# Hybrid block pair: the gated recurrence's keys, queries, level products and outputs rearranged over the engines

**Profiler page.** The page is one execution under the profiler, slowest core; times in us unless marked ns, Lnnn a source line. Parts: engine busy times, 40 slices in busy tenths (PEclk is TensorE's granted clock), DMA queues, the critical chain, the costliest instruction groups (busy, mean ns, idle before and its releaser), DMA issues.

```text
span 3642.6 us, 44305 instructions
## 1 busy us (share of the span) xinstructions
PE 3416.5 (94%) x18382; PEld 1920.0 (53%) x18382; DVE 1187.3 (33%) x2655; ACT 910.0 (25%) x1709; POOL 204.5 (6%) x226
## 2 busy tenths in 40 slices
PE   8999999999999999998999988979989999787999
PEld 4554555654554555654756776533335656653333
DVE  1224540022234640022443486120002434663011
ACT  1344220111344220114234231121113224211110
POOL 0000000000000000000000251010000000420000
PEclk9999999999999999999999999989999999888999
DMA  4221262311221362302101001169972110013897
GB/s 153 93 72 56 98 256 87 105 46 64 70 76 58 109 239 92 104 26 100 36 30 41 1 2 47 52 251 364 348 262 106 41 41 18 1 47 139 346 409 312
DMA packets 120118, 436.80 MB, mean 120 GB/s; under 512 B 13152, under 2 KB 15328, under 8 KB 119280
## 3 DMA queue, kind: packets, MB, share of 16 engines
q1 hardware_dynamic: 112896, 406.66, 30.3%
q0 software_dynamic: 7024, 27.30, 2.2%
HBM read 421.29 MB, written 12.62 MB: 119 GB/s over the span
## 4 chain that ended last, share of the span: by engine, by line
PE 85%; DVE 6%; DMA 4%; ACT 3%; issue 2%; POOL 0%; SPq 0%; DVEq 0%; ACTq 0%; POOLq 0%
PE bank L1680 82%; DMA ring<-in_stream 2%; PE bank L1795 1%; PE bank L770 0%; DMA h_sb<-in_stream 0%; ACT work L2042 0%; DVE h_sb L2363 0%; DVE work L1395 0%; DVE work L2200 0%; DVE work L2202 0%; DVE work L1463 0%; DMA work<-in_stream 0%; DVE small L1462 0%; PE bank L1867 0%; DMA work<-tokens,slot_tok 0%
## 5 line engine op out<-in xcount | busy, mean ns | idle before, releaser
L1680 PE MATMUL bank<-h_sb,ring 128*128 128x512 f32 (+2 forms) x3200 | 1249.1, 547 | 26.2 <-ACT h_sb L1001 8.2
L1680 PEld LDWEIGHTS bank<-h_sb,ring 128*128 128x128 f32 (+1 forms) x3200 | 590.6, 190 | 582.3 <-issue 539.0
L1680 PE MATMUL bank<-y_sb,ring 128*128 128x512 f32 (+1 forms) x1152 | 474.1, 573 | 9.7 <-DVEq L218 9.7
L1680 PEld LDWEIGHTS bank<-y_sb,ring 128*128 128x128 f32 x1152 | 219.1, 191 | 259.7 <-issue 245.1
L2002 ACT ACTIVATE work<-bank 128x512 f32<-128x512 f32 (+1 forms) x256 | 129.7, 516 | 754.6 <-PE bank L1680 650.4
L1680 PE MATMUL bank<-work 128*64 128x128 f32 (+6 forms) x1952 | 284.7, 345 | 15.2 <-ACT work L2042 4.2
L1680 PE MATMUL bank<-ring,h_sb 128*128 128x128 f32 (+2 forms) x2144 | 286.4, 313 | 1.4 <-ACT work L1116 0.7
L1680 PEld LDWEIGHTS bank<-ring,h_sb 128*128 128x128 f32 (+2 forms) x2144 | 232.4, 186 | 43.9 <-issue 40.7
L1680 PEld LDWEIGHTS bank<-work 64*128 64x128 f32 (+2 forms) x1952 | 179.5, 171 | 101.9 <-issue 66.0
L1680 PE MATMUL bank<-ring,work 128*64 128x512 f32 (+1 forms) x800 | 212.3, 602 | 3.2 <-DMA ring<-in_stream 3.2
L1680 PE MATMUL bank<-y_sb,work 128*64 128x128 f32 (+2 forms) x920 | 170.8, 437 | 0.7 <-DMA work<-in_stream 0.3
(11 more groups left out here) (304 smaller groups left out, 3420.4 us busy)
## 6 DMA issues: line engine op xcount, KB each, us to landing
ring<-in_stream SPq DMA_DIRECT2D x578, 512.0 KB, 5.0
y_sb<-in_stream SPq DMA_DIRECT2D x110, 512.0 KB, 8.1
h_sb<-in_stream SPq DMA_DIRECT2D x40, 512.0 KB, 14.8
work<-in_stream SPq DMA_DIRECT2D x20, 512.0 KB, 15.2
work<-in_bias SPq DMA_DIRECT2D x2, 2688.0 KB, 9.2
tokens<-work POOLq DMA_DIRECT2D x10, 512.0 KB, 4.4
work<-forget POOLq DMA_DIRECT2D x2, 1536.0 KB, 7.0
x_sb<-in_xT SPq DMA_DIRECT2D x4, 512.0 KB, 5.9
```

Of the source, the lines that this page charges most:

```text
L1680: return nc.tensor.matmul(o, a, b, start=first, stop=last, skip_group_check=True)
```

**Timings so far.**

- time, median of 3 runs (lowest to highest): 3647.05 us (3642.81 to 3648.89)
- span of the profiled execution: 3642.6 us
- TensorE busy: 3416.5 us (94%), 18382 matmul instructions
- VectorE, ScalarE, GpSimd busy: 1187.3, 910.0, 204.5 us
- chain that ended last, by engine: TensorE 85%, VectorE 6%, DMA 4%, ScalarE 3%
- recurrence of layer 0, first key transpose to the output projection: 2064.7 to 2268.8 us
- the same of layer 1: 3092.2 to 3272.6 us

**Task.**

```python
def step(s, xs):                       # one chunk of tokens of one head
    qc, kc, gc, vc = xs                # gc: log of the forget gate, kc = 1 - gate
    a = jnp.cumsum(gc, axis=2)
    diff = a[:, :, :, None, :] - a[:, :, None, :, :]
    decay = jnp.exp(jnp.where(causal[:, :, None], diff, -jnp.inf))
    scores = jnp.sum(qc[:, :, :, None, :] * kc[:, :, None, :, :] * decay, axis=-1)
    o = jnp.einsum('bhts,bhsv->bhtv', scores, vc) + jnp.einsum('bhtk,bhkv->bhtv', qc * jnp.exp(a), s)
    a_last = a[:, :, -1:, :]
    s_new = jnp.exp(a_last[:, :, 0, :, None]) * s + jnp.einsum('bhsk,bhsv->bhkv', kc * jnp.exp(a_last - a), vc)
    return s_new, o
...
o_l = o_l + ol                         # forward plus reversed
y_l = _rmsnorm(o_l, norm_w) * jax.nn.silu(_heads(g_l, HG_DV))
```

**Change tried.**

- Keys are taken as logarithms: one array of cumulated decay minus log key is formed per pass, and ScalarE's exponential of a level's early half gives the scaled key at once. VectorE's multiplications with the keys go. The key of a whole pass is made by six ScalarE exponentials with a bias per chunk.
- The queries' multiplications of five levels go to GpSimd; VectorE keeps those of the last two levels.
- Levels 64 and 32 are multiplied as blocks (64x64, and two of 32x32, per head) into two further banks, and ScalarE copies just those blocks. The other six products per head fill 384 columns of the four banks, and the masked copies take 384 instead of 512 columns. Of the 16 full products per chunk 12 are left.
- The outputs of both directions are added in two PSUM banks for a whole pair of heads, and read once per pair by ScalarE. VectorE's additions per chunk go. The pair's norm is finished in the third chunk of the pass after the next pair's first, and its squares are summed one pass later than before.
- The keys are transposed at the end of the pass ahead, with its last outputs behind the next pass's first products.
- The rotation tables are overwritten by key tiles, and loaded again for layer 1. Weights of the output projection that go to the three slots of the gate's weights wait until the recurrence is done.

```diff
+        def log_keys(eng, i):
             p, d = PASSES[i]
-            by = lambda v: v.rearrange("p (c n) -> p c n", c=N_CH)
...
-            return eng.tensor_tensor(by(k_exp), ends, by(hg_a[d][:, p, :]), ALU.subtract)
+            return eng.tensor_tensor(keys_log, hg_a[d][:, p, :], hg_z[:, 3 * d + p, :], ALU.subtract)
...
-            eng.tensor_tensor(x_early, edge, early, ALU.subtract)
+            if m > 1:
+                eng.tensor_tensor(x_early, edge, level_halves(keys_log, l, d, m)[0], ALU.subtract)
             return eng.tensor_tensor(x_late, late, edge, ALU.subtract)
...
+        def late_queries(eng, l, i, n):
+            (p, d), m = PASSES[i], LEVELS[n]
+            x_late = level_halves(level_sets(l)[i % 2][n], l, d, m)[1]
+            return eng.tensor_tensor(x_late, x_late, level_halves(hg_q[:, p, :], l, d, m)[1], ALU.mult)
...
# TensorE
+                def top_products(i, c):
+                    for n, m, early, late in top_blocks(PASSES[i][1]):
+                        v = level_sets(l)[i % 2][n]
+                        for hh in range(2):
+                            r, base = slice(hh * HD, hh * HD + HD), c * P
+                            if n == 0:
+                                claim(6 + hh, "top", hh)
+                            ins = mm(banks[6 + hh][early:early + m, late:late + m],
+                                     v[r, base + early:base + early + m], v[r, base + late:base + late + m], True, True)
+                    ins.then_inc(top_full, 1)
...
+                for i in range(len(PASSES)):
+                    for ci in range(N_CH):
+                        if ci == 0:
+                            pe.wait_ge(scaled_ready, 6 * l + i + 1)
+                            if i:
+                                pe.wait_ge(scaled_by_pool, 5 * l + i)
+                        made = products(i, ci) if wanted(l, FLOW[PASSES[i][1]][ci]) else None
+                        if 0 < ci < N_CH - 1:
+                            state(i, ci)
+                        if before:
+                            outputs(*before)
+                        if ci == 0:
+                            state(i, ci)
+                            if i in (3, 5):
+                                head_sums()
+                        if ci == N_CH - 1 and i + 1 < len(PASSES):
+                            keys_by_token[0] = turn_keys(i + 1)
+                        before = (i, ci, made) if made else None
+                outputs(*before)
+                head_sums()
...
# ScalarE
+                    for n, (_, m, early, late) in enumerate(blocks):
+                        rows, cols = slice(early, early + m), slice(late, late + m)
+                        me.link(A(of_tile[rows, :, cols], of_bank[rows, :, cols], ACT.Copy),
+                                top_ready if n == len(blocks) - 1 else None, wait=False)
...
+                        if wanted(l, FLOW[PASSES[i][1]][ci]):
+                            top_out(i, ci)
+                        if ci == 0 and i in (2, 4):
+                            pair_out()
+                        if ci == 0 and i in (3, 5):
+                            head_deviations()
...
+                        if ci == 0:
+                            key_exponentials(i + 1)
+                        if ci == 1:
+                            key_tile(l, i + 1)
+                        if ci == 2:
+                            query_exponentials(l, i + 1)
+                        for n in ((), (), (0,), (1, 2), (3, 4, 5), (6,))[ci]:
+                            level_exponentials(l, i + 1, n)
+                        if ci == N_CH - 1:
+                            keys_out()
...
# VectorE
+                        for k, b in enumerate((0, 2, 1, 3)):
+                            bank_full()
+                            hh, part = b // 2, b % 2
+                            me.link(V.copy_predicated(level_sums[d][ci % 2][:, hh * 384:(hh + 1) * 384],
+                                                      masks[:, part * 384:(part + 1) * 384], banks[b][:, 0:384]),
+                                    product_done, wait=False)
+                            if k == 1 and i + 1 < len(PASSES) and ci == 3:
+                                queries(i + 1)
+                            if k == 1 and i + 1 < len(PASSES) and last:
+                                level(i + 1, 5)
+                            if k == 1 and ci == 2 and i in (3, 5):
+                                normed(i // 2 - 1)
...
# GpSimd
                     for n in range(7):
                         me.link(level_difference(V, l, i, n), differences_ready, wait=False)
...
+                        if n >= 2:
+                            pool.wait_ge(level_exp, POOL_LEVELS * (5 * l + i - 1) + n - 1)
+                            ins = late_queries(V, l, i, n - 2)
```

More of the change, by code:

```diff
@@ L296, in ring_blocks @@
         def ring_blocks(l):
-            gate_slots = {places[first_gate[l] + n][0] for n in range(GATE_UNITS)}
+            gate_slots = late_slots(l)
             early, late = [], []
@@ L319, in head_norm_at, with top_sums_at, late_slots @@
         def head_norm_at(l):
[L321 to L327, removed]
+            at = ring_blocks(l)[1][1]
+            return ring[:, at:at + ALL]
+        def top_sums_at(l, d):
+            at = ring_blocks(l)[1][3]
+            return ring[:, at:at + 512] if d else flat(HG_FREE + 2 * ALL, 512)
+        def late_slots(l):
+            return {places[first_gate[l] + n][0] for n in range(GATE_UNITS)}
         @block.sync
@@ L355, in _ @@
                     if phase == "out2":
-                        sp.wait_ge(levels_read, 6 * l + (6 if places[unit][0] in last_level_slots(l) else 5))
+                        if places[unit][0] in late_slots(l):
+                            sp.wait_ge(late_free, l + 1)
+                        else:
+                            sp.wait_ge(levels_read, 6 * l + 5)
                     slot, _, earlier = places[unit]
@@ L417, in build @@
         hg_tmp = [flat(HG_FREE, ALL), flat(HG_FREE + ALL, ALL), y_sb[:, 6144:6912], y_sb[:, 6912:7680]]
[L418 to L422, removed]
+        k_exp, k_tok, keys_log = cpad[:, 0:ALL], y_sb[:, 6912:7680], levels_sb[:, 0:ALL]
+        key_tiles = [cst(C_TAB, ALL), cst(C_TAB + ALL, ALL)]
+        sums_at = [flat(HG_FREE, 2 * ALL), h_sb[:, 6 * ALL:8 * ALL]]
+        level_sums = [[v[:, n * ALL:(n + 1) * ALL] for n in range(2)] for v in sums_at]
+        states = [y_sb[:, 7680 + n * HD:7680 + (n + 1) * HD] for n in range(3)]
+        last_decs = [y_sb[:, 7936:7942], y_sb[:, 7948:7954]]
         lb_spare = y_sb[:, 7942:7948]
+        POOL_LEVELS = 5
         N_CH = ALL // P
@@ L638, in hgrn @@
                                                       k_exp[:, c * P:(c + 1) * P], ident)
+                            if i and c == 0:
+                                ins.then_inc(levels_read, 1)
                         ins.then_inc(full_for_act, 1)
[L640 to L695, removed]
@@ new lines, in level_product, with products @@
+                def level_product(i, c, hh, n):
+                    (p, d), r, cs = PASSES[i], slice(hh * HD, hh * HD + HD), slice(c * P, (c + 1) * P)
+                    v = level_sets(l)[i % 2]
+                    a = key_tiles[i % 2] if n >= 6 else v[n]
+                    bb = hg_q[:, p, :] if n == 7 else v[n]
+                    at = (n - 2) % 3 * P
+                    return mm(banks[2 * hh + n // 5][:, at:at + P], a[r, cs], bb[r, cs], True, True)
+                def products(i, ci):
+                    c, last = FLOW[PASSES[i][1]][ci], ci == N_CH - 1
+                    for n in range(2, 8):
+                        for hh in range(2):
+                            if n == 2:
+                                claim(2 * hh, "product")
+                            if n == 5:
+                                claim(2 * hh + 1, "product" if hh == 0 or last else "state")
+                            ins = level_product(i, c, hh, n)
+                            if n in (4, 7) and (last or (hh, n) != (1, 7)):
+                                ins.then_inc(full_for_dve, 1)
+                    if not last:
+                        freed["product"] += 1
+                    top_products(i, c)
+                    return freed["product"], freed["top"]
@@ new lines, in outputs @@
+                def outputs(i, ci, made):
+                    (p, d), c = PASSES[i], FLOW[PASSES[i][1]][ci]
+                    b, at = 4 + c // 4, slice(c % 4 * P, c % 4 * P + P)
+                    opens = d == 0 and c in (0, 4)
+                    if opens:
+                        claim(b, None)
+                    if ci:
+                        pe.wait_ge(state_ready, 5 * (6 * l + i) + ci)
+                        for hh in range(2):
+                            of = slice(hh * HD, hh * HD + HD)
+                            mm(banks[b][of, at], states[ci % 3][of, :], q_exp(l, i)[of, c * P:(c + 1) * P], opens, False)
```

(161 more changed lines are left out.)

166 lines of the change are left out of this document (60 added, 106 removed).

**Predicted.** The prediction took TensorE and VectorE as balanced in the recurrence, with TensorE waiting for VectorE; recurrences fall from 204 to about 170 and 180 to 136 us, so 70 to 75 us go: 3575 us, 8 in 10 between 3545 and 3612.

**Effect.** Change in run time: -2.4%.

The kernel after takes 3559.41 us (median of 4 runs, 3556.04 to 3561.7) against 3647.97 us beside it; the ratio is 0.9764, interval 0.9751 to 0.9777, so 88.6 us go, against about 72 forecast. The profiled execution after spans 3559.9 us.

A forecast was written before the change was run, and what follows sets the result against it.

The forecast's parts named there:

- The forecast's terms for the two recurrences: Recurrence lengths: layer 0 from 204 to about 170 us, layer 1 from 180 to about 136 us.
- VectorE leaves the path: In the recurrence, VectorE keeps about 16 us of work a pass and no longer holds TensorE up.
- The chunk, forecast at 4.4 us: One chunk of TensorE's work in a recurrence pass was taken to last 4.4 us after the change.
- the full products: In TensorE's chunk, four of 16 products go, saving some 0.5 us a chunk.
- the small blocks: Six small block products enter TensorE's chunk; in the adverse case a switch each costs 2 us a chunk, giving 3670 us.
- a cost of changing the operand's shape: On TensorE, changing tile shape costs something: the first two output instructions took 0.43 us, 14 more took 1.09 us.
- Layer 0, forecast at 170 us: The recurrence of layer 0 falls from 204 us to about 170 us.
- The passes of 27 to 28 us: With chunks at 4.4 us, a pass of layer 0's recurrence takes 27 to 28 us.
- GpSimd rises to about 20 us a pass, still under a pass: In the recurrence, GpSimd's work rises from 17 to about 20 us a pass, still less than a pass lasts.
- Layer 1, forecast at 136 us: The recurrence of layer 1 falls from 180 us to about 136 us, with passes of 21 to 22 us.
- the last pass before, 23.1 us at full clock: Layer 1's last pass, which prepares nothing, took 23.1 us undisturbed; passes after were expected near it.
- The norm still costs some microseconds in four passes: In four recurrence passes a pair's norm still costs some microseconds, since it stands between two masked copies.

**Why the prediction was right, and where its sizes were off.**

The forecast was 3575 us within 3545 to 3612 us; the kernel took 3559.4 us, 88.6 us less than before. The forecast's terms for the two recurrences (204 to 170 us and 180 to 136 us) add up to 78 us, of which it took 70 to 75 us; in the profiled executions the recurrences gave 92.6 us, and the rest was some 10 us longer.

The main cause of the gain is that VectorE no longer holds TensorE up in the recurrence. VectorE's busy time there fell from 286 to 180 us, and the waits of TensorE for it that the profile records fell from 48.5 to 19.2 us. With additions of about 2 us a chunk put back on VectorE behind the state's update, and nothing else changed, these waits were 52.9 us and the kernel took 3646.5 us against 3642.5 us of the kernel before: the whole gain was gone. That load was somewhat more than what VectorE had lost (315 against 286 us busy), so this shows the dependence and not a price per instruction. The relief shows most in layer 1, which gave 62.4 us: there the waits fell by 25 us, and the mean granted clock rose from 0.85 to 0.96. Layer 0 gave 30.2 us, its waits fell by 4 us only and its clock did not rise (0.94 and 0.93); what became shorter there is TensorE's chunk.

- **"VectorE leaves the path": right in the chunks, not at the heads of the passes.** Inside a pass most chunks run without a recorded wait, at 3.65 us. But in layer 0 TensorE waits 2.6 to 2.75 us at the head of four of the passes for the next pass's last levels, where it had waited 1.56 us before, and products behind that wait run slow (at one head sixteen take 2.08 us, not 1.16 us). VectorE kept some 18 us a pass there, against about 16 us forecast.
- **The chunk, forecast at 4.4 us, is 3.65 us; it was 4.74 us.** The products alone came out near the forecast, with 0.37 us gone, though not by its parts: the full products fell by 0.83 us, not 0.5 us, and the small blocks cost 0.46 us. The mis-sized term is one that the forecast left out: the new output code puts both heads' state products side by side, which takes the state and output products from 2.10 to 1.39 us a chunk. The forecast had read a cost of changing the operand's shape from the output instructions, and charged it to the new blocks alone. Two instructions of one head between groups of the other shape cost 0.36 us, four of both heads together 0.37 us, and the new order has two such groups less. The Trainium skill, page "TensorEngine Tiling (Array Packing)", section Key Properties, says that changing the tiling mode drains TensorE. The trace agrees with a cost at each change, but by an estimate from its rows of at most some 0.2 us (0.36 us for two instructions at a change, about 0.14 us without one), so two changes less make at most some 0.4 of the 0.71 us. The rest goes with the two heads' instructions standing together; no run prices the two apart. This order alone, put into the kernel before, gave 25 us (3621.7 us); undone in the kernel after, it cost 12 us (3572.4 us), all of it in layer 1.
- **Layer 0, forecast at 170 us, took 173.9 us; the reason was another one.** The passes of 27 to 28 us were right by two errors that cancel, which is luck: six chunks of 3.65 us and 0.9 us of key transposes are 22.8 us, and the rest is waiting at the head and slow products behind it.
- **"GpSimd rises to about 20 us a pass, still under a pass": the sum was right and the conclusion failed.** GpSimd is busy 17 to 20 us a pass, but stands some 8 to 10 us until ScalarE's first exponential, so it ends too late. And VectorE's last multiplications, beside it, take 1.24 and 2.17 us instead of 0.5 us. With all queries' products on VectorE again the kernel took 3543.0 us (ratio 0.9719), and a pass of layer 0 22.9 us at a granted clock of 1.00. The move of queries to GpSimd, a headline of the change, cost 16 us. The Trainium skill, page "SBUF — State Buffer", section "SBUF: two separate sides", says that VectorE with two SBUF inputs and a GpSimd instruction that reads SBUF lock each other out. The trace agrees for the multiplications, which end some 0.4 us behind the GpSimd instructions of 0.82 and 1.80 us that run beside them; the masked copies, one of whose inputs lies in PSUM, keep their 0.58 us.
- **Layer 1, forecast at 136 us, took 118.0 us.** The forecast took the last pass before, 23.1 us at full clock, as near the floor; passes now take 17 us. Part of it is the chunk. Part is the order of VectorE's queue: before, it waited 3.66 us for ScalarE ahead of copies that TensorE needed. With only the output order and a later place for VectorE's level multiplications, and all its instructions kept, the kernel before took 3603.9 us (ratio 0.9896), and layer 1 141.6 instead of 180.4 us.
- **"The norm still costs some microseconds in four passes": right in part.** A norm pass of layer 1 takes 19.4 us beside 17 us; in layer 0 the like pass takes 27.3 us, as its neighbours do. What the forecast missed is the worth of the new place: with the norm put back into the next pair's first chunk the kernel took 3584.6 us, 23 us more. That place was forced before, because the next outputs overwrote the accumulator; the sums in PSUM make the later place possible.

So some 38 us of the 88 can be had in the kernel before by the order of work alone, without any instruction less on any engine. What is left, some 50 us, lies with VectorE's smaller load, the fewer products and the norm's later place (23 us, measured in the kernel after). These prices were taken in different kernels and need not add up: the output order was worth 25 us in the one and 12 us in the other. How the rest divides among the narrower masked copies, the keys as logarithms and the outputs added in PSUM was not tried one by one.

**What to carry to other kernels.**

Read a queue as an order and not as a sum: look for an engine that waits for a slow producer while it holds, further back in the same queue, the copies that the critical engine needs, and move the waiting instruction behind them. Group TensorE's instructions by the shape of the left operand, both heads together. Before handing VectorE's work to GpSimd, see what GpSimd itself must wait for and whether VectorE's two-input instructions run beside it: a busy sum below the pass's length does not say that the chain ends in time.

**What the runs showed of the hardware that was not expected.**

- Two float32 instructions of one head between groups of another left operand's height (64 or 128 rows) took 0.36 us, and four of both heads, standing together, 0.37 us.
- Products of 64x64 and 32x32 blocks are cheap: twelve instructions in 0.46 us, and ScalarE's copies of the blocks from PSUM take about 0.22 us each.
- Longer chunks of TensorE can be free: with 0.7 us more in each, the passes of layer 0 kept their length, since the wait at their head shrank from 2.75 to 1.27 us and the sixteen products behind it took 1.16 us again (mean granted clock 0.98 against 0.93 over the recurrence).
- A VectorE multiplication of 128x384 with both inputs in SBUF stretched from 0.5 us to as much as 2.17 us beside GpSimd. It began with a GpSimd instruction of 1.80 us and ended some 0.4 us behind it.
